# Decode in a hybrid decoder step: keys gathered to scratch memory, turned on VectorE, scored one sequence ahead

**Profiler page.** The page is one execution under the profiler, slowest core; times in us unless marked ns, Lnnn a source line. Parts: engine busy times, 40 slices in busy tenths (PEclk is TensorE's granted clock), DMA queues, the critical chain, the costliest instruction groups (busy, mean ns, idle before and its releaser), DMA issues.

```text
span 1398.9 us, 19522 instructions
## 1 busy us (share of the span) xinstructions
PE 1351.4 (97%) x6993; PEld 1120.8 (80%) x6994; DVE 956.8 (68%) x923; ACT 795.3 (57%) x789; POOL 98.0 (7%) x128
## 2 busy tenths in 40 slices
PE   8799999989999999989999999999999999999995
PEld 6789898979767777667888888888888888888884
DVE  5533333355465444248888888889888888898886
ACT  4433333334544333126777777777777777777773
POOL 2100000002200000120001001010010010000101
PEclk9899999999999999979999999999999999999998
DMA  9453525222120422388999999999999999999991
GB/s 299 158 167 105 177 94 179 79 73 80 48 58 11 157 71 53 139 314 301 377 362 368 407 373 372 396 364 392 378 368 406 373 370 393 369 388 379 367 338 38
DMA packets 137302, 354.59 MB, mean 253 GB/s; under 512 B 18411, under 2 KB 54843, under 8 KB 137251
## 3 DMA queue, kind: packets, MB, share of 16 engines
q1 hardware_dynamic: 133643, 341.92, 66.7%
q0 software_dynamic: 3616, 12.09, 3.0%
HBM read 344.93 MB, written 9.20 MB: 253 GB/s over the span
## 4 chain that ended last, share of the span: by engine, by line
PE 88%; DVE 4%; SPq 3%; issue 2%; ACT 2%; POOL 1%; DMA 0%; DVEq 0%; POOLq 0%; ACTq 0%
PE PS L1607 25%; PE PS L1608 24%; PE PS L1609 24%; PE PS L1923 2%; PE PS L2061 1%; SPq L566 1%; SPq L564 1%; SPq L562 1%; PE PS L1992 1%; PE PS L1632 1%; PE PS L1899 1%; PE PS L2015 1%; PE PS L1808 1%; PE PS L1600 1%; PE PS L1781 1%
## 5 line engine op out<-in xcount | busy, mean ns | idle before, releaser
L1089 DVE TENSOR_TENSOR LOW<-RAW,UH 128x2048 fp32r<-128x2048 f32 x275 | 627.9, 2291 | 139.5 <-ACT UH L739 139.4
L739 ACT CAST UH<-RAW 128x2048 fp32r<-128x2048 f32 x275 | 526.2, 1914 | 245.2 <-PE PS L1609 245.2
L1607 PE MATMUL PS<-UH,XH 128*128 128x512 f32 (+1 forms) x768 | 287.7, 375 | 1.6 <-DVE XL L1485 1.6
L1608 PE MATMUL PS<-LOW,XH 128*128 128x512 f32 (+1 forms) x768 | 286.0, 372 | 0.0
L1609 PE MATMUL PS<-UH,XL 128*128 128x512 f32 (+1 forms) x768 | 285.4, 372 | 0.0
L1607 PEld LDWEIGHTS PS<-UH,XH 128*128 128x128 f32 x768 | 144.6, 188 | 27.3 <-DVE XL L1485 1.8
L1609 PEld LDWEIGHTS PS<-UH,XL 128*128 128x128 f32 x768 | 144.3, 188 | 25.6
L1608 PEld LDWEIGHTS PS<-LOW,XH 128*128 128x128 f32 x768 | 144.6, 188 | 24.6
L1607 PE MATMUL PS<-UH,ATH 128*128 128x512 f32 x352 | 137.9, 392 | 1.9 <-DVE ATL L1501 1.9
L1609 PE MATMUL PS<-UH,ATL 128*128 128x512 f32 x352 | 137.3, 390 | 0.0
L1608 PE MATMUL PS<-LOW,ATH 128*128 128x512 f32 x352 | 137.0, 389 | 0.0
(11 more groups left out here) (325 smaller groups left out, 1701.8 us busy)
## 6 DMA issues: line engine op xcount, KB each, us to landing
RAW<-in_moe_w_down SPq DMA_DIRECT2D x88, 1024.0 KB, 5.9
RAW<-in_moe_w_gate SPq DMA_DIRECT2D x64, 1024.0 KB, 5.9
RAW<-in_moe_w_up SPq DMA_DIRECT2D x64, 1024.0 KB, 5.9
RAW<-in_moe_w_gate SPq DMA_DIRECT2D x24, 768.0 KB, 7.7
RAW<-in_moe_w_up SPq DMA_DIRECT2D x24, 768.0 KB, 8.2
PAIR<-in_ffn_w_gate SPq DMA_DIRECT2D x11, 1024.0 KB, 5.4
PAIR<-in_ffn_w_up SPq DMA_DIRECT2D x11, 1024.0 KB, 8.0
RAW<-in_ffn_w_down SPq DMA_DIRECT2D x11, 1024.0 KB, 5.1
```

The source lines that it names most:

```text
L739: nc.scalar.copy(dst, src).then_inc(unit_high, 1)
L1089: V_.tensor_tensor(dst, src, high.bitcast(F32), ALU.subtract).then_inc(unit_low, 1)
L1607: mm(out, wh, xh, start=start, stop=False, skip_group_check=True)
L1608: mm(out, wh, xl, start=False, stop=False, skip_group_check=True)
```

**Starting point.**

| What | Value |
|---|---|
| time, median of 3 runs | 1400.39 us |
| the profiled execution's own time (span) | 1398.9 us |
| TensorE busy | 1351.4 us (97%) |
| VectorE busy | 956.8 us (68%) |
| ScalarE busy | 795.3 us (57%) |
| GpSimd busy | 98.0 us (7%) |
| DMA moved | 354.59 MB, 253 GB/s |
| chain that ended last | 88% TensorE, 4% VectorE, 3% SyncE's queue |

**Reference program.**

```python
q_lat = jnp.einsum('bqhn,chn->bqhc', q_nope, w_uk)          # 16 heads, 256 latents
s = jnp.einsum('bqhc,btc->bhqt', q_lat, ckv) + jnp.einsum('bqhr,btr->bhqt', q_pe, kpe)
...
p = jax.nn.softmax(s, axis=-1).astype(ckv.dtype)
o_lat = jnp.einsum('bhqt,btc->bqhc', p, ckv)
return jnp.einsum('bqhc,chv->bqhv', o_lat, w_uv)
...
past_ckv = cache_ckv[j][page_table].reshape(DB, -1, KV_LORA).astype(ckv_s.dtype)
past_kpe = cache_kpe[j][page_table].reshape(DB, -1, QK_ROPE).astype(kpe_s.dtype)
```

**Modification.** While the dense weights stream, SyncE copies the pages of one sequence after each dense load into scratch memory in HBM: the latents in page order, the rotary keys rearranged by position in groups of 32. In decode each sequence is then loaded without the page table, three ways: the rows (position-first, two buffers), the latents as 32-position blocks of 256-byte pieces (four copies), and the rotary keys three times over (one buffer from the second sequence on). VectorE turns the latents and rotary keys in place by 32x32 blocks, two sequences ahead; high and low parts are made from the turned tile in SBUF, in three pieces where there were six. The 24 transposes on TensorE and the copies on GpSimd are gone. A sequence's scores run before the preceding sequence's probabilities are turned, in banks that alternate by sequence. The latent channels are taken in even and odd halves throughout, which changes the layout of WUK and WUV to match.

```diff
@@ scratch memory and tiles
+    CKD = nc.dram_tensor("latents_gathered", (NB * PAST, KL), F32, kind="Internal").ap()
+    KPD = nc.dram_tensor("rotary_gathered", (NB, BLK, NG, ROPE), F32, kind="Internal").ap()
+    LC = [place(f"LC{i}", [P, NG, CQ], F32, off) for i, off in enumerate((A + 4 * NPG * KL, S7 + 4 * NG * CQ, S7))]
+    LR = [place(f"LR{i}", [3 * ROPE, NG, ROPE], F32, off) for i, off in enumerate((H_OFF + 8064, KVN_OFF))]
...
@@ SyncE: the dense stage
+        def gather_pages(b):
+            with sp.Fori(0, NPG) as i:
+                page = sp.value_load(PAGES[0:1, b * NPG:(b + 1) * NPG][:, bass.ds(i, 1)], min_val=0, max_val=nphys - 1)
+                sp.dma_start(CKD[b * PAST:(b + 1) * PAST, :].rearrange("(n a r) c -> n a (r c)", n=NPG, a=16)[bass.ds(i, 1)]
+                             .rearrange("e a x -> (e a) x"),
+                             a["cache_ckv"][0].rearrange("n (a r) c -> n a (r c)", a=16)[bass.ds(page, 1)]
+                             .rearrange("e a x -> (e a) x")).then_inc(pages_gathered, 16)
+                sp.dma_start(KPD[b].rearrange("i (n g) r -> i n g r", n=NPG)[:, bass.ds(i, 1)].rearrange("i e g r -> i (e g) r"),
+                             a["cache_kpe"][0].rearrange("n (g i) r -> n i g r", i=BLK)[bass.ds(page, 1)]
+                             .rearrange("e i g r -> (e i) g r")).then_inc(pages_gathered, 16)
         sp.wait_ge(x_pooled, NT)
-        sp.dma_start(G[0][:, :], a["g_mix"][1:2, :].partition_broadcast(TT)).then_inc(later_gain_in, 16)
+        sp.wait_ge(gains_in, 16)
+        sp.dma_start(G[0][:, :], a["g_mix"][1:2, :].partition_broadcast(TT)).then_inc(gains_in, 16)
+        sp.wait_ge(small_in, 16 * 6)
         for c in range(RING_D, NC):
             load_dense(sp, c, c % RING_D)
+            gather_pages(c - RING_D)
...
@@ SyncE: the decode loads
-        def load_cache(b):
-            with sp.Fori(0, NPG) as i:
-                page = sp.value_load(PAGES[0:1, b * NPG:(b + 1) * NPG][:, bass.ds(i, 1)], min_val=0, max_val=nphys - 1)
-                one, to = bass.ds(page, 1), bass.ds(i, 1)
-                sp.dma_start(CC[b % 3][:, to, 0:KL], a["cache_ckv"][0, one, :, :].rearrange("e p c -> p e c"))\
-                  .then_inc(cache_in[b % 3], 16)
-                sp.dma_start(CC[b % 3][:, to, KL:KL + ROPE], a["cache_kpe"][0, one, :, :].rearrange("e p c -> p e c"))\
-                  .then_inc(cache_in[b % 3], 16)
...
+        def load_rows(b):
+            sp.dma_start(CC[b % 2][:, :, :], CKD[b * PAST:(b + 1) * PAST, :].rearrange("(n p) c -> p n c", p=P))\
+              .then_inc(cache_in[b % 2], 16)
+        def load_latents(b):
+            i, rows = latents_tile(b), CKD[b * PAST:(b + 1) * PAST, :].rearrange("(g i) c -> i g c", i=BLK)
+            for q in range(4):
+                sp.dma_start(LC[i][q * BLK:(q + 1) * BLK, :, :], rows[:, :, q * CQ:(q + 1) * CQ]).then_inc(latents_in[i], 16)
+        def load_rotary(b):
+            for q in range(3):
+                sp.dma_start(LR[min(b, 1)][q * BLK:(q + 1) * BLK, :, :], KPD[b]).then_inc(rotary_in if b else first_keys_in, 16)
+        sp.wait_ge(pages_gathered, 16 * 2 * NPG * NB)
         sp.wait_ge(q_mm, 3 * NT)
-        for b in range(2):
-            load_cache(b)
+        load_latents(0)
+        load_rotary(0)
+        load_rows(0)
         sp.wait_ge(ql_mm, 2 * 2)
-        load_cache(2)
+        load_latents(1)
+        load_latents(2)
         for b in range(NB):
             sp.dma_start(KNEW[:, b, :], KVN[b * NS:(b + 1) * NS, 0, 0:KL]).then_inc(knew_in, 16)
+        sp.wait_ge(d_cte_dve, 3)
+        load_rows(1)
+        sp.wait_ge(v_ev, 6)
+        sp.wait_ge(ql_ev, 7)
+        sp.wait_ge(knew_in, 16 * NB)
+        sp.wait_ge(stored, 16 * (3 + 2 * NT))
+        load_rotary(1)
         sp.wait_ge(s_oc, H // 2)
         sp.wait_ge(ql_ev, 5)
-        sp.dma_start(WO[:, :, :], a["mla_w_o"][0].rearrange("(k p) n -> p k n", p=P)).then_inc(wo_in, 16)
-        for b in range(3, NB):
-            sp.wait_ge(d_o, b - 2)
-            load_cache(b)
+        sp.dma_start(WO[:, :, :], a["mla_w_o"][0].rearrange("(k p) n -> p k n", p=P)).then_inc(wukvo_in, 16)
+        for b in range(2, NB):
+            sp.wait_ge(d_cte_dve, 3 * b)
+            load_rotary(b)
+            if b + 1 < NB:
+                load_latents(b + 1)
+            sp.wait_ge(d_o, b - 1)
+            load_rows(b)
         sp.wait_ge(d_o, NB)
...
@@ GpSimd
-        for b in range(NB):
-            pool.wait_ge(kpe_copied, H + b)
-            pool.wait_ge(cache_in[b % 3], 16 * 2 * NPG * (b // 3 + 1))
-            nc.gpsimd.tensor_copy(CC[b % 3][:, :, KL + ROPE:KC].rearrange("p n (i r) -> p n i r", i=2),
-                                  CC[b % 3][:, :, KL:KL + ROPE].unsqueeze(2).to_broadcast([P, NPG, 2, ROPE])).then_inc(kpe_copied, 1)
...
@@ ScalarE
+        def keys_high(b, c):
+            act.wait_ge(keys_turned, 2 * b + (1 if c < 2 else 2))
+            if b >= 2:
+                act.wait_ge(d_s, b - 1)
+            if c < 2:
+                nc.scalar.copy(CTH[b % 2][:, c, :].rearrange("p (g i) -> p g i", i=BLK),
+                               LC[latents_tile(b)][:, :, c:CQ:2]).then_inc(d_cte_act, 1)
+            else:
+                nc.scalar.copy(CTR[b % 2][:, :], LR[min(b, 1)][:, :, :].rearrange("r g i -> r (g i)")).then_inc(d_cte_act, 1)
...
-        for b in range(NB):
-            if b + 1 < NB:
-                for g in range(3):
-                    cache_out(b + 1, g)
+        def probabilities(b):
             act.wait_ge(d_nm, b + 1)
-            nc.scalar.activation(PD[:, 0:PAST], PS[:, 0:2, :].rearrange("p b n -> p (b n)"), ACT.Exp, scale=SCALE,
+            if b:
+                act.wait_ge(d_pt, 3 * b)
+            first = score_bank(b, 0)
+            nc.scalar.activation(PD[:, 0:PAST], PS[:, first:first + 2, :].rearrange("p b n -> p (b n)"), ACT.Exp, scale=SCALE,
                                  bias=DS[:, 3:4], accum_out=DS[:, 4:5]).then_inc(d_exp, 1)
             nc.scalar.activation(PD[:, PAST:PAST + NS], DM[:, :], ACT.Exp, scale=SCALE,
                                  bias=DS[:, 3:4], accum_out=DS[:, 5:6]).then_inc(d_exp, 1)
-            if b + 1 < NB:
-                cache_out(b + 1, 3)
+        act.wait_ge(s_o, NAU)
+        for c in range(3):
+            keys_high(1, c)
+        probabilities(0)
+        for b in range(NB):
+            if b + 2 < NB:
+                for c in range(3):
+                    keys_high(b + 2, c)
             act.wait_ge(d_pt, 3 * b + 1)
-            nc.scalar.copy(PDT[:, 0:4, :].rearrange("p a q -> p (a q)"), PS[:, turn_bank("probs", b, 0), :]).then_inc(d_ptc_act, 1)
-            if b + 1 < NB:
-                cache_out(b + 1, 4)
-                cache_out(b + 1, 5)
+            nc.scalar.copy(PDT[:, 0:4, :].rearrange("p a q -> p (a q)"), PS[:, score_bank(b, 0), :]).then_inc(d_ptc_act, 1)
             if b:
                 latent_out(b - 1)
+            if b + 1 < NB:
+                probabilities(b + 1)
             if b >= NB - 2:
                 square(3, MIXED[b - NB + 2], x_mixed, 2 * (b - NB + 2) + 2, b - NB + 2, JUNK)
         latent_out(NB - 1)
...
@@ VectorE
+        def turn_latents(b):
+            i = latents_tile(b)
+            dve.wait_ge(latents_in[i], 16 * 4 * ((b + 1) // 2) if b else 16 * 7)
+            blocks = LC[i][:, :, :].rearrange("p g (j c) -> p g c j", c=2)
+            V_.transpose(blocks, blocks).then_inc(keys_turned, 1)
+        def turn_rotary(b):
+            if b:
+                dve.wait_ge(rotary_in, 16 * 3 * b)
+            flat = LR[min(b, 1)][:, :, :].rearrange("r g i -> r (g i)")
+            V_.transpose(flat, flat).then_inc(keys_turned, 1)
+        def keys_low(b, c):
+            dve.wait_ge(d_cte_act, 3 * b + c + 1)
+            if c < 2:
+                split = (slice(None), c, slice(None))
+                V_.tensor_tensor(CTL[b % 2][split].rearrange("p (g i) -> p g i", i=BLK), LC[latents_tile(b)][:, :, c:CQ:2],
+                                 CTH[b % 2][split].rearrange("p (g i) -> p g i", i=BLK).bitcast(F32),
+                                 ALU.subtract).then_inc(d_cte_dve, 1)
+            else:
+                rows = slice(ROPE, 2 * ROPE)
+                V_.tensor_tensor(CTR[b % 2][rows, :], LR[min(b, 1)][rows, :, :].rearrange("r g i -> r (g i)"),
+                                 CTR[b % 2][rows, :].bitcast(F32), ALU.subtract).then_inc(d_cte_dve, 1)
+        turn_latents(0)
+        turn_rotary(0)
         values_out(4)
-        for g in range(3, 6):
-            cache_out(0, g)
+        for c in range(3):
+            keys_low(0, c)
         for u in range(NAU + 4):
...
                       .then_inc(s_norm, 2 // len(parts))
             if u == 1:
                 values_out(5)
+            if u == NAU + 1:
+                turn_latents(1)
+            elif u == NAU + 2:
+                turn_rotary(1)
             if u - 4 in PAIR_DONE:
                 p = PAIR_DONE[u - 4]
```

(206 more changed lines are left out.)

**Effect.** Slower: a run takes 1.0% more time than it did.

The changed kernel is slower: 1415.87 us (1414.52 to 1420.84) against 1400.52 us (1399.56 to 1400.90), a ratio of 1.0103 with a 95% interval of 1.0067 to 1.0139. The profiled execution has a span of 1413.7 us against 1398.9 us, 14.8 us more.

A forecast was written before the change was run, and what follows sets the result against it. TensorE was taken to bound decode, busy 16.28 of 16.42 us in the second sequence. Gains of 16 and 5 us less costs of 8 and 3 us gave 10 us, hence 1390 us, range 1379 to 1403.

The forecast's parts named there:

- the transposes leave TensorE: Decode: three groups of key transposes, 3.2 us together, go, so TensorE's own work falls to about 13.2 us per sequence.
- VectorE is not too busy: Decode: turning estimated at 2.6 us per latent tile, 1.3 us for rotary, 1.3 us per low part; fits in 13.2 us.
- a loop through the load of the rotary keys: Decode: the single-buffered rotary tile loads after the preceding sequence's low parts, behind 1 MB of rows; taken as 13.7 us.
- I estimate 5.5 us until it lands: Decode: time for a rotary load behind 1 MB of rows, from 14.1 us for 4 MB and 2.0 us for a small copy.
- the loop of 13.6 us: Decode: 5.5 us load, 1.3 us turning, 1 us probability copies, 1.9 us score maximum, 3.9 us low parts.
- the gain of 16 us over six sequences: Decode: 13.7 us per sequence, 2.7 us less than before, over six sequences.
- of 5 us for the last: End of decode: the last sequence, whose scores come early, gives another 5 us.
- 8 us for the wait behind WO: Start of decode: VectorE waits for the third sequence's rotary keys behind WO before the first probability copies; 8 us net cost.
- 3 us for the first sequence's turning: Prompt: the first sequence's turning stands ahead of the prompt's softmax on VectorE, costing 3 us.
- the gather into scratch memory is free in the dense stage: Dense stage: queue and transfers have room for the gather, so nothing was charged.
- The way to slower that was named: Decode and start: half-rate 32x32 turn, late 256-byte pieces, 17 us per sequence, costlier start, 1407 us; chance of slower 0.15.

**Why the prediction was wrong.**

The prediction said 1390 us, 10 us faster, and the kernel became 15 us slower. The main cause is the place of one wait: VectorE waits for the next rotary keys, and ScalarE copies them, before the two copy the current probabilities, and that load is issued only after the previous output product. With only that turning moved behind the copies, the kernel took 1393.84 us instead of 1415.87 us, and from the third sequence on each took 12.9 us instead of 15.1 to 17.0 us.

- Right: the transposes leave TensorE, and its own work per sequence falls to 13.2 us. Measured: 12.9 to 13.2 us.
- Right: VectorE is not too busy. The latent turn was put at 2.6 us and took 2.30 us, the rotary turn at 1.3 us and took 1.24 us, a low part at 1.3 us and took 1.22 us. The Trainium skill, "Vector Engine (DVE) Microarchitecture Reference", 3.8, says that the 32x32 transpose sustains one element per cycle and lane; the trace agrees in so far as the turn of 2048 elements took 2.30 us, the time of a plain subtraction of that size (2.29 us).
- Right in kind: a loop through the load of the rotary keys, and the output projection's weights (WO, 4 MB) ahead of the first such load.
- Wrong, the step that failed: "I estimate 5.5 us until it lands", and with it the loop of 13.6 us, 2.7 us less than before. From the end of the output product to the landing it was 7.9 us: 0.4 us for the issue of the rows, 1.1 us until the last of three rotary copies is issued, and 6.4 us for that copy behind 1 MB of rows. The rest of the forecast loop, from the landing to the last low part, was put at 8.1 us and took 7.6 us, so the loop came to 15.5 us. With the rotary keys ahead of the rows a copy landed in 2.6 us and the pace fell to 12.9 to 13.6 us. The Trainium skill, "DMA: Bandwidth & Descriptors", section "Queues, rings and completion order", says that each DMA engine consumes the descriptors of a ring in order; the two latencies agree.
- Left out: a second path of the same loop. SyncE issues the rotary load behind a wait for the output product, and ScalarE copies the probabilities behind the rotary keys (0.9 us later), so the product's 4.3 us stand in a path that is as long as the one through VectorE's low parts. In three of the five turns after the first product it is longer: TensorE, having stood, ran its product partly at 1.2 GHz (5.4 us instead of 3.7 us; the granted clock was 0.68 during the one from 541.27 us), and two of these sequences took 17.0 us.
- Too large: the gain of 16 us over six sequences, and of 5 us for the last. The five that follow the first product took 16.3 us each, before and after; the sixth, with no keys left to load, gave 3.5 us and the last one 3.0 us.
- Too small: 8 us for the wait behind WO. The first output product ended 16.9 us late, of which 4.9 us were there at the prompt's end, so about 12 us belong to it. With the rotary load ahead of WO the first product ended 7.1 us earlier.
- Too small: 3 us for the first sequence's turning. TensorE stood for 6.2 us, the granted clock from 390 to 450 us was 0.83 (0.91 before), and the prompt ended 4.9 us later, although the transposes ahead of it were gone. With that turning inside the prompt's softmax loop it ended 6.3 us earlier.
- Not forecast: 4.5 us behind decode. Of these 1.0 us is work that moved: four products of the output projection (1.9 us) that stood ahead of the last output product now follow it, and every reordering tried keeps this 1.0 us. The other 3.5 us go with a lower granted clock, 0.58 instead of 0.67 in the routing and 0.54 instead of 1.00 at the first expert's start, where TensorE had waited 1.9 us for the gather of that expert's tokens. With the rotary turning alone moved, both clocks and these 3.5 us were as before; with all three orders changed 4.3 us were lost there again. What sets the clock there is open.
- Right: the gather into scratch memory is free in the dense stage (from 60 to 300 us TensorE is busy 238.8 us, 240.0 us before), and no charge was due for it.
- The way to slower that was named did not happen: the turn did not run at half rate, and in decode no wait of VectorE for the 256-byte pieces shows. The kernel became slower than the 1407 us given for it, by another cause.

With all three orders changed the kernel took 1388.84 us, close to the 1390 us forecast, but by another sum. In its trace the first product ends 1.2 us earlier than before, where 11 us of costs had been forecast; the other seven sequences give 16.7 us, where 21 us had; and 4.3 us are lost behind decode. The work that was moved was costed correctly; the waits that its order made were not.

**What to carry to other kernels.**

When work moves to an engine that has room, follow what that engine waits for in its program order: here 28 us of waiting for one small load stood ahead of copies that had nothing to do with it. Put such a load ahead of large ones in its queue, or place its consumer behind the urgent work; a second buffer for it is a third way, not tried here. To find a loop, go once round every semaphore, the issuing engine's waits among them, and add latencies from issue to landing as they are behind the neighbours in the queue, not alone.

**What the runs showed of the hardware that was not expected.**

The four copies of a sequence's latents in 256-byte pieces kept SyncE's queue for 6.2 to 6.6 us while they were issued, and 11.8 us behind WO, so an issue can hold back what follows it in the same program. With the rotary turning moved behind the copies, the DMA engines were busy 0.93 of the time at 193 GB/s, and the pace was still TensorE's; little room is left on the DMA engines.
